# The residual of the expert sum written into PSUM by ScalarE and VectorE, in place of residual matmuls

### What is the reference?

```python
ALPHA = (2 * DEPTH) ** 0.25          # DEPTH = 2

def moe(x, ...):
    idx, w = route(xf, w_router, bias)
    return routed_experts(xf, idx, w, ...) + swiglu(xf, ws_gate_up, ws_down)

for layer in range(DEPTH):
    h = diff_attention(x, ...) if layer % 2 == 0 else hgrn2(x, ...)
    x = layer_norm(ALPHA * x + h, ...)
    h = moe(x, ...)
    x = layer_norm(ALPHA * x + h, ...)      # this ALPHA * x is what the change moves
```

### What was edited?

Three short matmuls (`own_bank`) run on banks 1, 2 and 0 with `start=False, stop=True`; bank 3 already holds the shared expert's product. ScalarE then writes ALPHA times the high part of x over each bank, and VectorE adds ALPHA times the low part. The first scatter waits for the four banks and accumulates onto them. The residual matmuls, the two ALPHA matrices and the cut in the loop at turn 4 are gone. TensorE's wait for the overflow list (`ovf_ok`) stands ahead of `own_bank(0)`.

```diff
-SHARED_AT, RESIDUAL_AT = 2, 4
+SHARED_AT = 2
+SEED_ORDER = [1, 2, 0, 3]
...
-            def scatter(g, u, half, first=False, last=False):
+            def scatter(g, u, half, last=False):
...
-                                      start=first and y is y_hi, stop=last and y is y_lo, skip_group_check=True)
+                                      start=False, stop=last and y is y_lo, skip_group_check=True)
...
-                def residual():
-
-                    pe.wait_ge(alpha_ok, 2)
-                    for tt in range(TT):
-                        for half in range(HALVES):
-                            for a in (alpha_hi, alpha_lo):
-                                for part_ in (x_hi, x_lo):
-                                    pe.matmul(ps[:, tt * HALVES + half, :].rearrange("t (p j) -> t p j", j=J), a[:],
-                                              part_[:, tt, :, 64 * half:64 * (half + 1)].rearrange("t j p -> t p j"),
-                                              start=False, stop=False, skip_group_check=True)
...
+                def own_bank(bank):
+                    pe.matmul(ps[:, bank, :], x_hi[:, 0, 0, :], x_hi[:, 0, 0:4, :].rearrange("p j c -> p (j c)"),
+                              start=False, stop=True, skip_group_check=True).then_inc(seed_set, 1)
...
                     for q in (2, 3):
                         gate_up_quarter(g, q, gates)
+                    pe.wait_ge(xg_ev, 3 * g + 4)
+                    own_bank(1)
+                    own_bank(2)
                     pe.wait_ge(gates_ok, layer + 1)
...
                     turn_hidden(g, 0)
+                    pe.wait_ge(ovf_ok, layer + 1)
+                    own_bank(0)
                     shared_gate_up(1, range(2, J))
...
                     gather(g + 2, 0)
-                    pe.wait_ge(ovf_ok, layer + 1)
+                    pe.wait_ge(seed_ok, 4 * (layer + 1))
                     for half in range(HALVES):
-                        scatter(g, 0, half, first=True)
+                        scatter(g, 0, half)
...
-                steps(SHARED_AT, RESIDUAL_AT)
-                residual()
-                steps(RESIDUAL_AT, TURNS - 1)
+                steps(SHARED_AT, TURNS - 1)
...
+                def seed_high(n):
+                    tt, half = divmod(SEED_ORDER[n], HALVES)
+                    f(ps[:, SEED_ORDER[n], :].rearrange("t (p j) -> t p j", j=J),
+                      x_hi[:, tt, :, 64 * half:64 * (half + 1)].bitcast(F32).rearrange("t j p -> t p j"),
+                      scale=ALPHA).then_inc(seed_hi, 1)
...
                     placed(g, 0, columns_of(0))
+                    act.wait_ge(seed_set, 3 * layer + 2)
+                    seed_high(0)
+                    seed_high(1)
                     gate_silu(g + 1, 1, bank=7)
                     placed(g + 1, 1, columns_of(1))
                     hidden_turned(g, 0)
+                    act.wait_ge(seed_set, 3 * layer + 3)
+                    seed_high(2)
                     shared_silu(1)
+                    act.wait_ge(sh_hid, TT * (layer + 1))
+                    seed_high(3)
                     for half in range(HALVES):
                         high_part(g, half)
...
+                def seed_low(n):
+                    tt, half = divmod(SEED_ORDER[n], HALVES)
+                    bank = ps[:, SEED_ORDER[n], :].rearrange("t (p j) -> t p j", j=J)
+                    dve.wait_ge(seed_hi, 4 * layer + n + 1)
+                    stt(out=bank, in0=x_lo[:, tt, :, 64 * half:64 * (half + 1)].bitcast(F32).rearrange("t j p -> t p j"),
+                        scalar=ALPHA, in1=bank, op0=ALU.mult, op1=ALU.add).then_inc(seed_ok, 1)
...
                     hidden(base, 0)
+                    dve.wait_ge(x_split, TT * (layer + 1))
+                    seed_low(0)
+                    seed_low(1)
                     read_list(layer)
                     hidden(base + 1, 1, bank=7)
+                    seed_low(2)
                     shared(layer, 1)
                     one_hot(base + 2, FIXED, 0, columns_of(2), slot)
                     one_hot(base + 3, FIXED + 3, 1, columns_of(3), slot)
+                    seed_low(3)
```

More of the change, by code:

```diff
@@ L159, in build_trunk @@
         place = sb("place", [P, 2, SEQ], F32R)
-        alpha_hi, alpha_lo = sb("alpha_hi", [P, P], F32R), sb("alpha_lo", [P, P], F32R)
         y_hi = sb("y_hi", [P, HALVES, BANK], F32R)
@@ L315, in build_trunk @@
         quarter_ps, half_ps = sem("quarter_ps"), sem("half_ps")
-        mask_ok, alpha_ok, gates_ok = sem("mask_ok"), sem("alpha_ok"), sem("gates_ok")
+        mask_ok, gates_ok = sem("mask_ok"), sem("gates_ok")
+        seed_set, seed_hi, seed_ok = sem("seed_set"), sem("seed_hi"), sem("seed_ok")
         scores_clear, sq_ok = sem("scores_clear"), sem("sq_ok")
@@ L1598, in _ @@
             dve.wait_ge(const_in, 32)
-            ts_op(alpha_hi[:], ident, ALPHA, None, ALU.mult).then_inc(alpha_ok, 1)
-            dve.wait_ge(alpha_ok, 1)
-            stt(out=alpha_lo[:], in0=ident, scalar=ALPHA, in1=alpha_hi[:].bitcast(F32), op0=ALU.mult, op1=ALU.subtract).then_inc(alpha_ok, 1)
             link(tt_op(lam_prod, lam_row[:, 0::2, :], lam_row[:, 1::2, :], ALU.mult))
```

### Where does the old version spend its time?

One profiled execution on the slowest core, in us unless ns is written; L12 is line 12 of the kernel. 1 busy time (PEld: TensorE's weight loads), 2 busy tenths in 40 slices (PEclk: granted clock), 3 DMA queues, 4 the chain that ended last, 5 costly groups with the idle time before them and its releaser, 6 DMA issues.

```text
span 1311.3 us, 19418 instructions
## 1 busy us (share of the span) xinstructions
PE 1233.5 (94%) x7525; PEld 630.8 (48%) x7526; DVE 289.2 (22%) x667; ACT 317.9 (24%) x753; POOL 0.2 (0%) x4
## 2 busy tenths in 40 slices
PE   9998999999998988899999999999999998889896
PEld 5444554444444444444478555554444444444442
DVE  1233541101111111110305933511111111111013
ACT  1233322212122111222114531222122121222121
POOL 0000000000000000000000000000000000000000
PEclk9999999999999999999999999999999999999998
DMA  8363679999999999999853337699999999999995
GB/s 290 128 276 108 246 258 376 424 423 426 425 422 425 428 424 424 425 425 420 326 211 130 129 116 280 247 367 425 425 426 423 424 427 426 425 424 425 426 420 205
DMA packets 64768, 455.09 MB, mean 347 GB/s; under 512 B 5824, under 2 KB 6224, under 8 KB 30672
## 3 DMA queue, kind: packets, MB, share of 16 engines
q1 hardware_dynamic: 64720, 454.41, 84.7%
HBM read 453.34 MB, written 1.05 MB: 347 GB/s over the span
## 4 chain that ended last, share of the span: by engine, by line
PE 66%; DMA 27%; DVE 2%; ACT 2%; issue 1%; SPq 1%; DVEq 0%
PE ps L779 20%; DMA odd<-in_moe_w_gate_up 19%; PE ps L573 9%; PE ps L818 8%; PE ps L751 5%; PE ps L600 4%; DMA w_dn<-in_moe_w_down 4%; PE ps L584 4%; PE ps L829 4%; DMA w_gu<-in_moe_w_gate_up 2%; PE ps L840 2%; PE ps L929 1%; DMA stream<-in_hgrn_w_in 1%; PE ps L794 1%; PE ps L918 1%
## 5 line engine op out<-in xcount | busy, mean ns | idle before, releaser
L1190 ACT ACTIVATE work<-ps 128x256 f32<-128x256 f32 (+3 forms) x252 | 119.8, 477 | 620.4 <-PE ps L779 434.8
L779 PE MATMUL ps<-odd,work 128*64 128x512 f32 x832 | 195.7, 624 | 31.8 <-DMA odd<-in_moe_w_gate_up 31.5
L779 PE MATMUL ps<-stream,work 128*32 128x512 f32 x768 | 171.1, 598 | 11.2 <-DMA w_gu<-in_moe_w_gate_up 8.8
L779 PE MATMUL ps<-w_gu,work 128*32 128x512 f32 x768 | 171.2, 599 | 0.0
L573 PE MATMUL ps<-stream,xT 128*128 128x512 f32 x320 | 142.8, 597 | 0.4 <-DMA stream<-in_attn_w_in 0.2
L1852 DVE TENSOR_TENSOR y_lo<-ps,y_hi 128x512 fp32r<-128x512 f32 x104 | 71.9, 692 | 302.1 <-ACT y_hi L1190 302.1
L779 PEld LDWEIGHTS ps<-odd,work 128*64 128x64 f32 x832 | 66.4, 143 | 148.1 <-issue 148.1
L1847 DVE SCALAR_TENSOR_TENSOR work<-work,small,ps 128x256 f32<-128x256 f32 x52 | 25.0, 481 | 478.6 <-ACT work L1190 463.6
L751 PE MATMUL ps<-pick,x_hi 128*128 128x256 f32 x416 | 114.2, 307 | 0.0
L751 PEld LDWEIGHTS ps<-pick,x_hi 128*128 128x128 f32 x416 | 78.9, 190 | 58.9 <-issue 58.9
L751 PE MATMUL ps<-pick,x_lo 128*128 128x256 f32 x416 | 103.5, 282 | 0.0
(11 more groups left out here) (220 smaller groups left out, 1053.5 us busy)
## 6 DMA issues: line engine op xcount, KB each, us to landing
w_gu<-in_moe_w_gate_up SPq DMA_DIRECT2D x44, 2048.0 KB, 22.7
odd<-in_moe_w_gate_up SPq DMA_DIRECT2D x44, 2048.0 KB, 24.5
w_dn<-in_moe_w_down SPq DMA_DIRECT2D x52, 1024.0 KB, 25.5
odd<-in_moe_w_down SPq DMA_DIRECT2D x48, 1024.0 KB, 22.3
stream<-in_moe_w_gate_up SPq DMA_DIRECT2D x22, 2048.0 KB, 16.6
stream<-in_moe_w_down SPq DMA_DIRECT2D x24, 1024.0 KB, 23.9
odd<-in_moe_w_gate_up SPq DMA_DIRECT2D x16, 1024.0 KB, 16.9
stream<-in_hgrn_w_in SPq DMA_DIRECT2D x8, 2048.0 KB, 8.6
```

What stands on the lines that cost most here:

```text
L779: t = pe.matmul(ps[a:b, bank, :], xg[:, u, j, a:b], gate_up_of(s)[:, j * BANK:(j + 1) * BANK], start=(j == 0), stop=(j == J - 1))
L1190: return nc.scalar.activation(out_, in_, func, **kw)
```

### What were the times without the change?

| | |
|---|---|
| median of three runs | 1314.1 us |
| the profiled execution | 1313.1 us, its span 1311.3 us |
| TensorE matmuls (PE) busy | 1233.5 us, 94% of the span |
| ScalarE (ACT) busy | 317.9 us, 24% |
| VectorE (DVE) busy | 289.2 us, 22% |
| DMA, mean over the span | 347 GB/s, 455.09 MB in all |
| residual matmuls (line 929) | 32, of two layers |

### What did the forecast say?

The prediction took weight loading to bound the expert loops, so the removed 15.9 us gain about nothing; openers ahead of the loop add 1.4 us to 1314.1 us, giving 1315.5 us, range 1312.0 to 1319.0.

### Did it help?

Run time stayed within half a per cent, up by 0.25%.

The changed kernel takes 1317.44 us, the median of 20 runs (1313.67 to 1322.71), beside 1314.36 us for the kernel before in as many runs (1311.8 to 1317.5). The ratio is 1.0025, with a 95% interval of 1.0015 to 1.0035: 3.1 us slower, small but real. The profiled execution took 1315.93 us, its span is 1314.0 us (1311.3 before). So the pair of traces shows 2.7 us of the loss.

What follows compares the result with a forecast made beforehand.

Steps and rivals of the forecast that it cites:

- The residual matmuls are hidden behind the weights: Loops over the experts: weights set the time, so removing 15.9 us of residual matmuls from TensorE gains about nothing.
- Issued 8 us earlier it only queues 8 us longer: Transfer behind the residual matmuls: issued 8 us earlier, it waits 8 us longer in the queue, so nothing is gained.
- the long transfer: Weight transfer right behind the residual matmuls in the chain of waits, 26.20 us from issue to landing, queued behind others.
- A turn's work on TensorE: One loop turn over five experts: TensorE needs about 32 us, while loading 15.7 MB of weights takes 37 us.
- the queue doesn't run dry: Loop over the experts: the DMA queue never runs dry after 225 us, so earlier issue of loads brings nothing.
- Three openers a layer cost 0.7 us on TensorE where the queue runs dry: Ahead of the loop: three bank-opening matmuls of 0.23 us add 0.7 us per layer, 1.4 us in all.
- Seeds of 0.60 and 0.69 us that stall nobody: Ahead of the first scatter: eight seeds, 0.60 us each on ScalarE, 0.69 us on VectorE, mostly in idle time, no stall.
- The factor of three that was named as the strongest risk: Seeds reading x in strides of 128 cost three times as much, holding the first scatter about 2 us per layer: 1319.5 us.
- Sum: 1314.1 + 1.4 us: Whole kernel: 1314.1 us plus 1.4 us for the openers gives 1315.5 us, no measurable change.

### Why was the prediction right, and what it missed?

The time it gave was 1315.5 us, 1.4 us over before, and no measurable change; measured were 3.1 us (1317.44 us; a ratio of 1.0015 to 1.0035). That lies within its range, but it is a change clear of noise. The nearness is in part luck: a term of the size of the one that was counted was missing, and a second set of twelve runs of the same kernel had a median of 1319.84 us, 5.5 us over the kernel before beside it and above the range's end of 1319.0 us.

**The main cause of the measured slowdown is the loop that is no longer cut, a step that the prediction didn't have.** The residual matmuls stood between two loops of TensorE; without them the two became one, and TensorE's program behind it came to lie differently. With nothing but the cut put back, an empty split that runs nothing, the changed kernel took 1313.9 us, as the kernel before (1314.4 us), where the change itself took 1319.8 us on the same chip. A cut at another turn gave 1313.5 us, a cut in the first layer alone 1312.4 us (the kernel before beside them 1315.7 us). What a cut gives back lies not in that loop, but in the mixer of the next layer, which the change doesn't touch: from layer 0's last down product to layer 1's shared matmuls, less the openers (the three short matmuls a layer that open the banks), the chain takes 237.0 and 239.1 us in two traces of the change and 233.8 to 234.2 us in three with a cut. Against the kernel before, with 235.9 us, this stretch is 1.1 us longer in the first pair of traces, and the openers' 1.5 us complete the loss. So the openers are the larger part of the difference of these two traces; yet a kernel with the openers and a cut is no slower than before, since its mixer is 2 us faster.

How the position of the code does it was read from traces and isn't shown by a run of its own. TensorE stands 1.48 and 1.79 us in the middle of bursts of small matmuls with nothing to wait for; the changed kernel with a cut does so once, 1.26 to 1.52 us (the kernel before twice, 1.41 and 1.43 us). Being uncut isn't enough for it: two more uncut kernels, the change with each opener run four times and the kernel before with its residual matmuls at turn 2, don't stop there at all and take 234.8 and 234.7 us for the stretch. Code comes in packets of 16 KB on a queue of its own, 35 in the kernel before and 31 in the changed one, and which instructions a packet ends with moves with the code ahead of it. All 14 such stops in eleven traces begin within 0.5 us of the end of a code packet that came while the DMA engines were full of weights (a share of 0.97 or more in the microsecond ahead of it and during it); seven other packets of these bursts' stretch went by under that load without a stop, and none of those that met idle DMA engines has one. So the stops are, by all signs, TensorE waiting for code that shares the DMA engines with the weights. The Trainium skill, "Runtime: NRT & Kernel Launch", section "Instruction fetch mechanics", says that each engine fetches 16 KiB blocks by itself, that crossing a block is mostly hidden, and that a taken branch to a block not at hand isn't. The sizes agree with this case's packets (0.57 MB in 35, 16 KB each). Outside these bursts no stop of over 1 us stands on a chain of waits, which agrees with "mostly hidden"; the 14 stops of 1.1 to 1.8 us don't, if they are what they seem. A load of weights in that mixer took 16.5 us or more in the four uncut kernels and 16.1 us or less in the seven others, and in those four alone a code packet, 1.1 us on one of 16 DMA engines, falls within it. That this lengthens the load is likely, but no run tested it.

Point by point:

- *The residual matmuls are hidden behind the weights, so that removing 15.9 us of TensorE gains nothing.* Right. With the residual matmuls left out and nothing else changed, the kernel took 1314.9 us beside 1315.1 us. The waits of TensorE for the gate and up product's weights (line 779 before, 780 after: us, times, longest) show where the time went, before and after the change:

```profile
PE ps L779 <- DMA odd<-in_moe_w_gate_up: 31.5, 12, 3.2
PE ps L779 <- DMA w_gu<-in_moe_w_gate_up: 8.8, 9, 1.9
...
PE ps L780 <- DMA odd<-in_moe_w_gate_up: 29.9, 15, 3.2
PE ps L780 <- DMA w_gu<-in_moe_w_gate_up: 20.0, 12, 1.8
```

  9.6 us of the 15.9 us became waiting for weights, and much of the rest is time at half clock. Behind turn 4 of layer 0 both can be seen in 30 us, before and after (the granted clock is the column before the last two):

```profile
350.00:380.00 30.00, 29.89 (x169) 11.72 (x169) 2.81 (x7) 3.71 (x12) 0.00 (x0) 1.00 1.01 426
...
350.00:380.00 30.00, 25.20 (x162) 11.14 (x162) 3.08 (x7) 4.09 (x13) 0.00 (x0) 0.94 1.01 425
```

  "Issued 8 us earlier it only queues 8 us longer" held in its effect: the first loads behind the residual matmuls are issued 5.3 us earlier (360.07 us, before 365.34 us), and the long transfer, issued 21.8 us behind those matmuls and not right behind them, 0.4 us earlier (379.57 and 379.94 us); it takes 27.36 us instead of 26.20 us. A turn's work on TensorE was given as about 32 us of 37; the rows that it used make it 34 us (311.01 less 7.96 us busy, over the 8.9 turns of 37 us in 330 us, some of it at half clock). The weights set the time all the same. That the queue doesn't run dry held at turn 4, not throughout: with the residual matmuls moved to turn 2, in one uncut loop, the kernel took 1323.3 us, 7.6 us over before, as the DMA share fell to 0.77 there.
- *Three openers a layer cost 0.7 us on TensorE where the queue runs dry.* The size was right: 0.75 us in each layer, in every trace that has them, and 2.83 us with four times as many. In the medians of the kernels that had openers and the cut the 1.5 us can't be seen (1314.7 and 1315.5 us beside 1315.1 us, with intervals that reach up to 1.6 us over before). So the traces bear the term out, and the medians neither refute nor confirm it.
- *Seeds of 0.60 and 0.69 us that stall nobody.* The sizes were off: 1.05 to 1.09 us on ScalarE and 1.04 to 1.06 us on VectorE, for reads in strides of 128 elements, 1.8 and 1.5 times the 0.60 and 0.69 us. The factor of three that was named as the strongest risk didn't come. The conclusion held: the first scatter started no later than the openers had made it.
- *Sum: 1314.1 + 1.4 us.* This is the step that failed. The sum counted the instructions that came and went, and took everything behind the loop as unchanged because no line of it changed. The missing term is 1.1 us in the traces against the kernel before, and 3 to 5 us against the same change with a cut.

### What carries over to other kernels?

Work taken off an engine that waits for weights was worth nothing here, and work put where the load queue runs dry cost its full length in every trace: look first at which of the two a stretch is, and whether the backlog is already there. A change that shortens or merges code on an engine can move time into a stage it doesn't touch; when two traces part where no line differs, compare that engine's gaps with no releaser and the times of the code packets beside them, and try the same change with the code's length kept. Where a few us decide, an edit that runs nothing, as a loop split in two, may be worth more than the change itself.

### What did the runs show of the hardware that was not expected?

- A loop split in two with nothing at the split was worth 3 to 6 us in a kernel of 1314 us, through a stage behind it.
- In nine of eleven traces TensorE stopped once or twice for 1.1 to 1.8 us in bursts of small matmuls (82 in 1.23 us), with nothing to wait for, each time as a code packet of 16 KB ended whose transfer met DMA engines full of weights.
- A PSUM bank was seeded by ScalarE and VectorE and accumulated onto by TensorE, behind a matmul with `start=False` that had written the whole bank. The Trainium skill, "PSUM — Partial Sum Buffer", section "The four PSUM rules", says why: writes of those two engines don't touch the bits by which a matmul adds or overwrites, and a matmul's write sets them. No run here left an opener out.
- With the residual matmuls gone and TensorE idle longer in the loop, the mean granted clock of an execution was 0.980 to 0.981, not 0.984, without a cost as long as the falls came where it waited for weights anyway. In one execution they came at 592 us, after a 3.1 us wait, and at 670 us, after a 3.3 us wait, where TensorE set the time.
